# Feed-forward of a two-block transformer on eight cores: the second-up-half and down weights fed unsplit as fp32, in two column tiles

**Profile.** How to read it: one execution, slowest core, us unless ns; L and a number is a source line. 1 busy time by engine, 2 the same in 40 slices (tenths; PEclk the granted TensorE clock), 3 DMA queues, 4 the chain that set the end, 5 groups by cost and what they waited for, 6 DMA issues and landing times.

```text
span 778.0 us, 9920 instructions; the slowest of 8 cores (769.1 to 778.0 us)
## 1 busy us (share of the span) xinstructions
PE 672.9 (86%) x3421; PEld 518.9 (67%) x3421; DVE 542.3 (70%) x1021; ACT 408.9 (53%) x673; POOL 29.7 (4%) x22
## 2 busy tenths in 40 slices
PE   0399877887997999999999999999879898988895
PEld 0378765776876888887888877787534554555673
DVE  2687666674755746636757468555987689799996
ACT  2773343722334344542244677436766666797771
POOL 0000002600000000000000220000000000000000
PEclk9978877786897999999999999999999998999887
DMA  8995643101011011001107636638783889999950
GB/s 231 342 334 173 204 150 129 55 0 55 1 55 54 2 54 56 34 22 55 55 1 216 216 140 207 216 110 261 271 311 127 274 269 326 346 320 324 329 209 13
DMA packets 22993, 127.40 MB, mean 164 GB/s; under 512 B 2944, under 2 KB 3200, under 8 KB 11424
## 3 DMA queue, kind: packets, MB, share of 16 engines
q1 hardware_dynamic: 19120, 115.56, 43.8%
q10 hardware_dynamic: 3536, 10.94, 5.1%
q0 software_dynamic: 288, 0.28, 0.2%
HBM read 123.36 MB, written 2.36 MB: 162 GB/s over the span
## 4 chain that ended last, share of the span: by engine, by line
PE 51%; DVE 26%; ACT 7%; issue 7%; DMA 7%; SPq 0%; DVEq 0%; ACTq 0%
PE pj L1160 32%; DVE w_lo L888 7%; PE po L1407 6%; DVE a_lo L888 5%; DMA arena<-in_ada_t 3%; PE pt L1362 3%; DMA arena<-in_b_gate 2%; DVE arena L1820 2%; ACT w_hi L1453 2%; PE pt L1311 1%; PE sc L1227 1%; DVE arena L1993 1%; PE sc L1331 1%; PE sc L1246 1%; DMA raw<-in_weights 1%
## 5 line engine op out<-in xcount | busy, mean ns | idle before, releaser
L1160 PE MATMUL pj<-w_hi,a_hi 128*128 128x512 f32 (+2 forms) x492 | 208.2, 423 | 13.6 <-DVE w_lo L888 7.6
L1160 PE MATMUL pj<-w_hi,a_lo 128*128 128x512 f32 (+2 forms) x492 | 197.5, 401 | 0.0
L1160 PE MATMUL pj<-w_lo,a_hi 128*128 128x512 f32 (+2 forms) x492 | 196.9, 400 | 0.0
L888 DVE TENSOR_TENSOR w_lo<-raw,w_hi 128x1024 fp32r<-128x1024 f32 x88 | 104.5, 1225 | 34.4 <-ACT w_hi L1453 33.3
L1160 PEld LDWEIGHTS pj<-w_hi,a_hi 128*128 128x128 f32 (+1 forms) x492 | 94.7, 193 | 34.3 <-DVE w_lo L888 9.5
L1160 PEld LDWEIGHTS pj<-w_hi,a_lo 128*128 128x128 f32 (+1 forms) x492 | 94.2, 191 | 24.4 <-issue 0.4
L1453 ACT ACTIVATE w_hi<-raw 128x1024 fp32r<-128x1024 f32 x88 | 89.9, 1053 | 37.7 <-DMA raw<-in_weights 17.4
L1160 PEld LDWEIGHTS pj<-w_lo,a_hi 128*128 128x128 f32 (+1 forms) x492 | 94.9, 193 | 18.2 <-issue 0.4
L1507 ACT ACTIVATE arena<-sc,nmax 128x512 f32<-128x512 f32 (+5 forms) x76 | 40.6, 537 | 95.9 <-DVE nmax L2010 49.5
L1407 PE MATMUL po<-arena 128*128 128x64 f32 (+2 forms) x400 | 54.4, 283 | 17.3 <-ACT arena L1597 12.5
L888 DVE TENSOR_TENSOR a_lo<-arena,a_hi 128x1024 fp32r<-128x1024 f32 x56 | 65.9, 1220 | 0.6 <-ACT a_hi L1453 0.2
(11 more groups left out here) (281 smaller groups left out, 986.8 us busy)
## 6 DMA issues: line engine op xcount, KB each, us to landing
raw<-in_weights SPq DMA_DIRECT2D x52, 1024.0 KB, 6.5
arena<-in_weights SPq DMA_DIRECT2D x45, 1024.0 KB, 9.9
arena<-in_ada_t SPq DMA_DIRECT2D x12, 1024.0 KB, 21.1
arena<-in_x ACTq DMA_DIRECT2D x4, 512.0 KB, 13.9
arena<-in_x ACTq DMA_DIRECT2D x1, 2048.0 KB, 12.9
x_rows<-arena ACTq DMA_DIRECT2D x4, 512.0 KB, 3.7
arena<-in_mem ACTq DMA_DIRECT2D x1, 1024.0 KB, 13.2
arena<-in_b_gate ACTq DMA_DIRECT2D x6, 136.0 KB
```

Of the source, the lines that this page charges most:

```text
L888: return V.tensor_tensor(lo[:, z].rearrange("p k n -> p (k n)"), raw_ring[pl.raw_slot[u]][:, half], hi[:, z].rearrange("p k n -> p (k n)") ...
L1160: mm = pe.matmul(dst, st[x], mv[y], start=b["first"] and i == 0 and z == 0, stop=b["last"] and i == last and z == 2)
```

**Timings so far.**

| what | value |
| --- | --- |
| time, median of 3 runs (range) | 780.16 us (778.46 to 781.52) |
| profiled execution: its time, its span on the slowest core | 779.85 us, 778.0 us |
| spans of the 8 cores | 769.1 to 778.0 us |
| busy share of the span: TensorE, VectorE, ScalarE | 86%, 70%, 53% |
| last three of 40 slices, GB/s | 329, 209, 13 |
| last seven of 40 slices, VectorE busy tenths | 8, 9, 7, 9, 9, 9, 6 |

**Reference program.**

```python
def second_block(x, ...):                 # D = 1024, D_FF = 2816, 512 tokens, float32
    ...                                   # conv, block attention and memory branches, x = x + merged @ w_o
    h2 = rmsnorm_2(x, g_ffn)
    a, b = jnp.split(h2 @ w_up, 2, axis=-1)
    a = causal_dwconv3(a, ffn_conv_w, ffn_conv_b)
    x = x + (jax.nn.silu(a) * b) @ w_down
    return x
```

**Modification.** UB and DN units are no longer split. Their matmuls read the raw fp32 unit as moving operand and plain fp32 activations as stationary operand (64 columns), one matmul per 128-row block. Even blocks go to output rows 0 to 63 and odd blocks to rows 64 to 127, which the later addition sums as before. Such a unit's raw slot is free again when its last matmul is done, not when its low part is written. The ring of split weights holds UA and UX units only, and a unit is split at most four units ahead of its use. The high/low packing of the activations is dropped.

```diff
+SPLIT_AHEAD = 4
...
+    pl.direct = {b["u"] for b in pl.beats if b["name"] in ("UB", "DN")}
+    pl.nth_split = [sum(p not in pl.direct for p in range(u)) for u in range(nu)]
...
     for u in range(o, nu):
+        if u in pl.direct:
+            pl.w_slot.append(None)
+            continue
...
     for u in range(2, nu):
-        at = pl.w_prev[u] + 1 if h < u < h + 6 and u != h + 1 else u - 1 if u <= o else o - 1 if u == o + 1 else o if u <= o + 4 else pl.w_prev[u] + 1
+        if u in pl.direct:
+            continue
+        at = pl.w_prev[u] + 1 if h < u < h + 6 and u != h + 1 else u - 1 if u <= o else o - 1 if u == o + 1 else o if u <= o + 4 else max(pl.w_prev[u] + 1, u - SPLIT_AHEAD)
...
+        def wait_raw(eng, u):
+
+            r = pl.raw_slot[u]
+            eng.wait_ge(raw_in[r], 16 * (pl.raw_slot[:u].count(r) + 1))
...
                     p = pl.raw_prev[u]
-                    if p is not None:
+                    if p in pl.direct:
+                        wait_beat(sp, pl.unit_end[p])
+                    elif p is not None:
                         for half in range(2):
                             wait_lo(sp, p, half)
...
+                    if direct:
+                        wv = raw_ring[pl.raw_slot[b["u"]]].rearrange("p h (k n) -> p h k n", k=2)
+                        for i, (a, q) in enumerate(b["kts"]):
+                            if i == (last + 1) // 2:
+                                for k in b["mid"]:
+                                    step(k)
+
+                            st = own_x2[:, a - OWN_H] if b["name"] == "UB" else own_act[:, b["g"] % 2, a]
+                            mm = pe.matmul(bank[OWN * (i % 2):OWN * (i % 2) + OWN, 0:n], st, wv[:, q // 2, q % 2, 0:n],
+                                           start=b["first"] and i < 2, stop=b["last"] and i >= last - 1)
+                        mm.then_inc(beat_done, 1)
+                        return
...
-                        if packed:
-
-                            st = pack_h[:, a - OWN_H] if b["name"] == "UB" else pack_act[:, b["g"] % 2, a]
-                            for z, y in enumerate((wh, wl)):
-                                mm = pe.matmul(dst, st, y[:, q, 0:n], start=b["first"] and i == 0 and z == 0,
-                                               stop=b["last"] and i == last and z == 1)
-                            continue
...
-                        link(V.tensor_tensor(abuf[:, 0:nb, 0:OWN], fsi[:, 0:nb], p4[:, 0:nb, 0:OWN], ALU.mult))
                         wait_own_slot(dve, s)
-                        z = pack_act[:, s["g"] % 2, 0:nb]
-                        link(V.tensor_copy(z[:, :, 0:OWN], abuf[:, 0:nb, 0:OWN]))
-                        f(V.tensor_tensor(z[:, :, OWN:2 * OWN], abuf[:, 0:nb, 0:OWN], z[:, :, 0:OWN].bitcast(F32),
-                                          ALU.subtract))
+                        f(V.tensor_tensor(own_act[:, s["g"] % 2, 0:nb], fsi[:, 0:nb], p4[:, 0:nb, 0:OWN], ALU.mult))
```

More of the change, by code:

```diff
@@ L574, in finish_plan @@
         ring = ring[1:] + ring[:1]
-    before = lambda slots: [max((p for p in range(u) if slots[p] == slots[u]), default=None) for u in range(nu)]
+    before = lambda slots: [max((p for p in range(u) if slots[p] == slots[u]), default=None)
+                            if slots[u] is not None else None for u in range(nu)]
     pl.raw_prev, pl.w_prev = before(pl.raw_slot), before(pl.w_slot)
@@ L756, in build @@
         raw_ring += [halves(view(28, 48))[:, :, 20 * 256:], halves(view(16, 8)), halves(view(56, 8))]
-        pack_h = a_hi[:, 4:6].rearrange("p k n -> p (k n)").rearrange("p (k n) -> p k n", n=2 * OWN)
-        pack_act = a_hi[:, 6:8].rearrange("p k (b n) -> p k b n", n=2 * OWN)
+        own_x2 = part(82, 0, 8 * OWN, "p (k t) -> p k t", t=OWN)
+        own_act = part(68, 0, 8 * OWN, "p (s b t) -> p s b t", s=2, b=4)
         fold = part(76, 0, OWN)
@@ L827, in build @@
         raw_in = [sem(f"raw_in{i}") for i in range(9)]
-        pack_ready = sem("pack_ready")
-        pack_lo_ready = sem("pack_lo_ready")
+        x2_turned = sem("x2_turned")
         fold_ready = sem("fold_ready")
@@ L879, in wait_lo @@
         def wait_lo(eng, u, half):
-            eng.wait_ge(lo_dve_ready, 2 * u + half + 1)
+            eng.wait_ge(lo_dve_ready, 2 * pl.nth_split[u] + half + 1)
+        def wait_raw(eng, u):
+            r = pl.raw_slot[u]
+            eng.wait_ge(raw_in[r], 16 * (pl.raw_slot[:u].count(r) + 1))
         def low(V, eng, u, half):
-            eng.wait_ge(hi_ready, 2 * u + half + 1)
+            eng.wait_ge(hi_ready, 2 * pl.nth_split[u] + half + 1)
             z = slice(2 * half, 2 * half + 2)
@@ L1121, in projection @@
                         return hidden_layer(b)
+                    direct = b["u"] in pl.direct
                     if b["unit_first"]:
-                        wait_lo(pe, b["u"], 0)
+                        if direct:
+                            wait_raw(pe, b["u"])
+                        else:
+                            wait_lo(pe, b["u"], 0)
                     if b["first"] and b["name"] != "DN" and b["bank_prev"] is not None:
@@ L1131, in projection @@
                     wait_activations(pe, b)
-                    wh, wl = hi_ring[pl.w_slot[b["u"]]], lo_ring[pl.w_slot[b["u"]]]
                     n = b["n"]
                     bank = sc[b["bank"]] if b["name"] == "DN" else pj[b["bank"]]
-                    packed = b["name"] in ("UB", "DN")
-                    dst = bank[slice(0, P) if packed else rows_of(b), 0:n]
                     if b["name"] == "UB" and b["g"] == 0 and b["first"]:
-                        pe.wait_ge(pack_ready, 2)
-                        pe.wait_ge(pack_lo_ready, 2)
+                        pe.wait_ge(x2_turned, 2)
                     last = len(b["kts"]) - 1
+                    if direct:
+                        wv = raw_ring[pl.raw_slot[b["u"]]].rearrange("p h (k n) -> p h k n", k=2)
[8 more added lines that the diff above has]
+                        return
+                    wh, wl = hi_ring[pl.w_slot[b["u"]]], lo_ring[pl.w_slot[b["u"]]]
+                    dst = bank[rows_of(b), 0:n]
                     for i, (a, q) in enumerate(b["kts"]):
@@ L1144, in projection @@
                                 step(k)
-                        if (b["unit_first"] or packed) and q == 2:
+                        if b["unit_first"] and q == 2:
                             wait_lo(pe, b["u"], 1)
-                        if packed:
-                            st = pack_h[:, a - OWN_H] if b["name"] == "UB" else pack_act[:, b["g"] % 2, a]
-                            for z, y in enumerate((wh, wl)):
-                                mm = pe.matmul(dst, st, y[:, q, 0:n], start=b["first"] and i == 0 and z == 0,
-                                               stop=b["last"] and i == last and z == 1)
-                            continue
                         if b.get("own"):
@@ L1444, in high @@
                     if half == 0:
-                        r = pl.raw_slot[u]
-                        act.wait_ge(raw_in[r], 16 * (pl.raw_slot[:u].count(r) + 1))
+                        wait_raw(act, u)
                         if pl.w_prev[u] is not None:
@@ L1581, in take @@
                         wait_own_slot(act, s)
+                        if s["src"] == "x2":
+                            k8 = s["kt"] - OWN_H
+                            A(own_x2[:, k8:k8 + 4], own_turned(s)[:, :, 0:OWN], ACT.Copy).then_inc(x2_turned, 1)
                         done(A(own_hi[:, s["kt"]:s["kt"] + 4, 0:R], own_turned(s), ACT.Copy,
                                scale=0.5 if s["src"] == "merged" else 1.0), high_taken, "h")
-                        if s["src"] == "x2":
-                            A(pack_h[:, s["kt"]:s["kt"] + 4, 0:OWN], own_hi[:, s["kt"]:s["kt"] + 4, 0:OWN].bitcast(F32),
-                              ACT.Copy).then_inc(pack_ready, 1)
                         return
@@ L2179, in take @@
                                                  own_hi[:, kt, 0:R].bitcast(F32), ALU.mult, ALU.subtract))
-                        if s["src"] == "x2":
-                            V.tensor_copy(pack_h[:, kt, OWN:2 * OWN], own_lo[:, kt, 0:OWN].bitcast(F32)
-                                          ).then_inc(pack_lo_ready, 1)
                     elif kind == "trh":
```

**After the run.** The kernel now needs 1.4% less time.

| | median | range | runs |
| --- | --- | --- | --- |
| before | 780.84 us | 778.46 to 782.24 | 4 |
| after | 769.47 us | 768.05 to 772.77 | 4 |

The ratio after to before is 0.9859, with a 95% interval of 0.9821 to 0.9896: the kernel is 11 us, or 1.4%, faster. The profiled execution took 770.18 us; its slowest core is core 2, with a span of 768.2 us (before: core 4, 778.0 us). Some executions of these kernels ran in a slower state, in which the cores of one die, or of both, had a lower granted clock and the time was longer; all times and ratios here are of runs outside that state.

A forecast was written before the change was run, and what follows sets the result against it. VectorE bounded the kernel before, the weight stream after: last unit at about 752 us, some 2 us of matmuls and 8.4 us to the end give 762 us; 3 us for TensorE makes 765 us, range 757 to 784 us.

The forecast's parts named there:

- VectorE sets the end before, and 51 us of its work leave: Feed-forward: VectorE, busy 19.75 of 20 us, ends the kernel; 21 of 33 units leave the split, freeing some 51 us.
- The stream becomes the limit and ends at about 752 us: Feed-forward weight loads: bytes and rate stay the same, become the limit, and the last unit still lands at about 752 us.
- TensorE's price of a direct unit: Unsplit unit's matmuls: 1.8 us before, 4.0 us in a row, 2.0 us if two column tiles overlap, with some loss.
- the strongest way to the other side: Column tiles do not overlap: 21 units cost TensorE 46 us more, ending near 810 us; slower overall had chance 0.21.
- 13 us for idle time: Feed-forward, if tiles do not overlap: TensorE's idle time, about 2 us in 20, takes up some 13 of 46 us.
- Keeping pace with the stream, 3 us: End of feed-forward: TensorE runs slightly behind the weight stream, through weight loads and ends of units; 3 us added.
- 2 us for the last unit's own matmuls: End of feed-forward: after the last weights land, that unit's matmuls take some 2 us more.
- the chain that was added for the end: Kernel end: from the start of the last group of matmuls to the span's end, 8.4 us as before.

**Why the prediction was right in direction and a little too hopeful in size.**

**VectorE sets the end before, and 51 us of its work leave: right, and it is the main cause.** The kernel gained 11 us because VectorE no longer makes the low parts of 21 units. With that work put back alone, as subtractions that nobody reads, the kernel took 779.94 us, against 780.84 before and 769.47 after. VectorE's busy time from 700 to 720 us went from 19.75 us before to 8.20 after and to 19.48 with the work back. ScalarE's relief gave nothing by itself: ScalarE stayed relieved in that run.

**51 us saved, 11 us gained.** The difference was not lost anywhere; VectorE had only been slightly ahead of two other limits. After the change the DMA engines run at a share of 1.0 from 700 to 740 us, and TensorE is busy 20.0 of 20 us from 680 to 700. With half of the bytes of the unsplit (direct) units left out the kernel took 759.18 us and TensorE's waits from 660 us to its last group came to under 1 us, so the stream is worth 10 us more and then TensorE ends it.

**The stream becomes the limit and ends at about 752 us: right.** It ended at about 753 us on the slowest core. But it acted earlier than the prediction had it: not by the landing of the last unit, which TensorE reached 8 us later, but by waits at 724 and 737 us.

**TensorE's price of a direct unit depends on the two column tiles, output rows 0 to 63 and 64 to 127, overlapping: right, and cheaper than expected.** I had 2.0 us a unit with some loss; it is 1.76 us, less than the 1.84 us of the eight fp32r matmuls before. With every block in one tile the unit took 3.48 us and the kernel 792.87 us, 12 us slower than before the change. That was the strongest way to the other side, which the prediction put near 810 us. Its price was too high to begin with: it took 4.0 us for a unit in a row, 2.2 us more than before, from two fp32 matmul instructions of another stage that took 1.0 us together. At the measured 3.48 us, 21 units cost 34 us more and not 46. The rest is that it added the extra work to the old time and took off 13 us for idle time, while TensorE no longer waited for VectorE and had a granted clock of 1.00 from 680 to 760 us (0.81 to 0.96 there before the change). In the Trainium skill, "TensorEngine Tiling (Array Packing)", the section Overview gives up to 2x for a stationary of at most 64 columns; 3.48 over 1.76 us is 1.98x, so the trace agrees.

**Keeping pace with the stream, 3 us: this term was mis-sized.** Between the last landing and the start of the last group of matmuls the prediction had 5 us: 2 us for the last unit's own matmuls and 3 us for TensorE being behind. The last group began at 760.8 us, 8 us after the stream's end. The 2 us were counted twice, since the last group is the last unit's matmuls and the chain that was added for the end begins with it; so 3 us stand against 8. That chain took 7.4 us, for the 8.4 us put down. And the sum ends at the end of the slowest core's span, while the measured time is longer than that span: 770.18 for 768.2 us in the profiled execution, 779.85 for 778.0 us before. Those 2 us were left out, and they are almost half of the 4.5 us between 765 and 769.47 us.

Two things stand behind the 8 us. First, a direct unit keeps its raw slot until its last matmul, not until its low part is written. I had read that in the diff and given it no price: the queue waited once 12.1 us for the first of those units, and the DMA share at 660 to 680 us fell from 0.93 to 0.80. One more raw slot brought it back to 0.93 and the time to 766.59 us, 2 to 3 us less, an amount whose interval still overlaps that of the kernel after. Second, with the weights late TensorE waited at 724 to 726 and at 737 to 742 us, then worked without a pause from 742 to 760 us, at a granted clock of 0.50 until 746 us, and so ran on past the stream's end. The second of those waits, 4.7 us, was for the copy of a finished PSUM bank, which stood in ScalarE's order behind splits whose weights had not landed. This second part is read from the timeline; no run took it away alone. Splitting units two ahead of their use instead of four did not cure it: that kernel took 774.06 us, since TensorE then waited 10.8 us for low parts.

**What to carry to other kernels.**

An engine at 99% of a stretch is worth relieving, but the gain is the distance to the next limit, not the work removed: here 51 us of VectorE bought 11 us, since the weight stream and TensorE stood right behind it. Work that is moved onto the consumer also holds its buffers for longer, so count the slots again. When what is still prepared ahead falls due matters too: two units ahead instead of four cost 5 us. In this kernel plain fp32 on a 64-column stationary was as cheap as two fp32r products (1.76 for 1.84 us a unit) only with the blocks spread over two column tiles, and, where transposes cut a unit, in turn within each half.

**What the runs showed of the hardware.**

Two column tiles overlapped almost fully with fp32 operands: 1.76 us for eight instructions of 512 columns, 3.48 us in one tile. Neighbours in program order need not alternate: with the four blocks of a unit in the order 0, 2, 1, 3, where even blocks go to one tile and odd ones to the other, an uncut unit also took 1.76 us, and a matmul of the following unit (the one into the PSUM bank sc at 694.11 us) started 0.02 us after one into the bank pj and ahead of three more pj instructions that come first in the program. In the Trainium skill, "TensorE: Matmul & The Clock Gate", the section Part 3: Packing small matmuls — row/col tiling says that matmuls start in strict program order without reordering; here the measurement differs, and it decides. Where transposes cut a unit the order did matter: 1.8 us for a half with its two blocks in one tile, 1.0 us with them in two.

The granted clock fell after TensorE's waits in the kernel after the change: it was 1.00 from 680 to 720 us, with TensorE busy nearly all the time, and 0.91 and 0.83 in the two stretches with and behind its waits. With half of the direct bytes left out, and under 1 us of waits, it stayed at 1.00 until 740 us. After the wait that ended at 742 us the granted clock was 0.50 until about 746 us, which is the lower of the two levels, 1.2 GHz; fp32r matmuls followed each other after 0.43 us there and after 0.23 us from 747 us on. So part of what that wait cost was paid after it. Not every wait did this: with units split two ahead, TensorE was busy 16.38 of 20 us from 740 to 760 us at a granted clock of 1.00.
